# Gate, branch and output weights in split fp32r passes instead of fp32, in a macaron encoder block on eight cores

**Profiler page.** How to read it: one execution, slowest core, us unless ns; L and a number is a source line. 1 busy time by engine, 2 the same in 40 slices (tenths; PEclk the granted TensorE clock), 3 DMA queues, 4 the chain that set the end, 5 groups by cost and what they waited for, 6 DMA issues and landing times.

```text
span 1043.2 us, 12429 instructions; the slowest of 8 cores (1033.7 to 1043.2 us)
## 1 busy us (share of the span) xinstructions
PE 1002.2 (96%) x4534; PEld 803.6 (77%) x4534; DVE 758.5 (73%) x793; ACT 428.4 (41%) x672; POOL 592.1 (57%) x400
## 2 busy tenths in 40 slices
PE   4789999999999999999999999899999999999998
PEld 3658878888888888888888888678789966636887
DVE  4796669585968778685859589789995364355997
ACT  6644142333333242324333342463522347425775
POOL 2488478787887887878878878497810013000000
PEclk9899999999999999999999999999999988999999
DMA  7242012121121121121211111402413796899993
GB/s 245 68 141 94 21 41 81 41 63 59 46 76 41 41 81 41 41 81 40 78 44 61 61 41 51 141 21 75 143 52 97 230 297 215 255 279 323 337 322 126
DMA packets 33070, 119.81 MB, mean 115 GB/s; under 512 B 3681, under 2 KB 3938, under 8 KB 32882
## 3 DMA queue, kind: packets, MB, share of 16 engines
q1 hardware_dynamic: 32832, 118.87, 36.0%
q10 hardware_dynamic: 178, 0.15, 0.1%
HBM read 118.48 MB, written 0.52 MB: 114 GB/s over the span
## 4 chain that ended last, share of the span: by engine, by line
PE 78%; POOL 7%; DVE 5%; DMA 5%; issue 3%; ACT 2%; SPq 0%; ACTq 0%; POOLq 0%; DVEq 0%
PE pair L956 13%; PE pair L958 12%; PE pair L957 12%; PE pair L1038 5%; PE pair L1040 5%; PE pair L1039 5%; PE pair L909 5%; PE pair L911 5%; PE pair L910 5%; DMA raw<-in_weights 5%; PE pair L1195 2%; PE pair L1378 2%; POOL unit_los L634 1%; POOL third_lo L634 1%; DVE x L1818 1%
## 5 line engine op out<-in xcount | busy, mean ns | idle before, releaser
L956 PE MATMUL pair<-hs_hi,unit_his 128*128 128x512 f32 x616 | 244.9, 397 | 14.8 <-DVE hs_lo L1884 4.9
L958 PE MATMUL pair<-hs_hi,unit_los 128*128 128x512 f32 x616 | 242.6, 394 | 0.0
L957 PE MATMUL pair<-hs_lo,unit_his 128*128 128x512 f32 x616 | 242.4, 393 | 0.0
L1827 DVE SCALAR_TENSOR_TENSOR x<-pair,x 128x1024 f32<-128x1024 f32 x126 | 154.1, 1224 | 15.3
L735 POOL TENSOR_TENSOR unit_los<-raw,unit_his 128x512 fp32r<-128x512 f32 x101 | 141.6, 1404 | 39.2 <-ACT unit_his L731 38.4
L956 PEld LDWEIGHTS pair<-hs_hi,unit_his 128*128 128x128 f32 x616 | 117.6, 191 | 43.8 <-DVE hs_lo L1884 7.1
L958 PEld LDWEIGHTS pair<-hs_hi,unit_los 128*128 128x128 f32 x616 | 117.2, 190 | 24.9
L957 PEld LDWEIGHTS pair<-hs_lo,unit_his 128*128 128x128 f32 x616 | 117.8, 191 | 24.0
L735 POOL TENSOR_TENSOR unit_los<-keep,unit_his 128x512 fp32r<-128x512 f32 x60 | 90.8, 1514 | 27.2 <-ACT unit_his L731 27.2
L731 ACT ACTIVATE unit_his<-raw 128x512 fp32r<-128x512 f32 x101 | 63.3, 629 | 99.8 <-PE pair L958 80.6
L731 ACT ACTIVATE unit_his<-keep 128x512 fp32r<-128x512 f32 x60 | 38.0, 633 | 152.7 <-POOL keep L720 90.4
(11 more groups left out here) (465 smaller groups left out, 2025.1 us busy)
## 6 DMA issues: line engine op xcount, KB each, us to landing
raw<-in_weights SPq DMA_DIRECT2D x207, 512.0 KB, 5.5
x<-in_xrows SPq DMA_DIRECT2D x8, 512.0 KB, 12.6
x<-in_xT SPq DMA_DIRECT2D x8, 512.0 KB, 10.5
memx<-in_memT SPq DMA_DIRECT2D x1, 1024.0 KB, 6.5
out_x<-y_out SPq DMA_DIRECT2D x2, 256.0 KB, 2.2
cst<-in_constants SPq DMA_DIRECT2D x1, 257.0 KB
cols<-in_columns SPq DMA_DIRECT2D x1, 98.0 KB, 2.6
p_sw<-in_pos ACTq DMA_DIRECT2D x1, 96.0 KB
```

What stands on the lines that cost most here:

```text
L956: pe.matmul(dst, hi[:, w], hs_hi[:, i, k, :], start=k == 0 and i not in CHAINED, stop=False, skip_group_check=True)
L957: pe.matmul(dst, hi[:, w], hs_lo[:, i, k, :], start=False, stop=False, skip_group_check=True)
L958: return pe.matmul(dst, lo[:, w], hs_hi[:, i, k, :], start=False, stop=k == 3, skip_group_check=True)
L1827: dve.scalar_tensor_tensor(xs, pair[b][:, :].rearrange("p (d t) -> p d t", d=2), -0.5 if i == P7 else 0.5, xs, ALU.mult, ALU.add).then_inc ...
```

**Starting point.**

- time, median of 3 runs: 1043.17 us (1041.28 to 1044.59)
- profiled execution: 1045.16 us; span of its slowest core 1043.2 us
- spans of the eight cores: 1033.7 to 1043.2 us, granted clock 0.984 to 0.990
- busy over the span: PE 1002.2 us (96%), DVE 758.5 (73%), ACT 428.4 (41%), POOL 592.1 (57%)
- read from HBM: 118.48 MB

**Computes.**

```python
x = x + 0.5 * swiglu(rms_norm(x, ffn1_norm), ffn1_w_in, ffn1_w_out)
h = rms_norm(x, mix_norm)
(m_q, m_k, m_v, m_i, m_f, m_o, s_q, s_k, s_v, c_q, gate_pre) = split(h @ w_in)
y_a = sigmoid(m_o) * rms_norm(mlstm(silu(conv(m_q)), silu(conv(m_k)), m_v, m_i, m_f))
y_b = swa_sinks(rope(rms_norm(s_q)), rope(rms_norm(s_k)), s_v, sw_sinks)
y_c = mem_attention(rms_norm(c_q), c_k, c_v)          # c_k, c_v from 256 memory tokens
g_a, g_b, g_c = split(sigmoid(gate_pre + b_gate), 3)  # 3 x 1024 wide
merged = g_a * (y_a @ w_br_ml) + g_b * (y_b @ w_br_sw) + g_c * (y_c @ w_br_mx)
x = x + merged @ w_out                                # w_br_*: 512 x 1024, w_out: 1024 x 1024
x = x + 0.5 * swiglu(rms_norm(x, ffn2_norm), ffn2_w_in, ffn2_w_out)
```

**Modification.** The fourth block of each gate, the 12 branch blocks and the 8 output blocks become split blocks. `y_c`, `y_b`, `y_a` and the transposed gated sum `mt`, which were copied once out of their banks, are each rounded by ScalarE and then get a low part by a subtraction on VectorE. The splits of the added blocks are put into the programs of ScalarE, VectorE and GpSimd, and the waits of the loads are moved to the split instead of the matmuls.

```diff
--- before.py
+++ after.py
@@ -106,11 +106,7 @@
 
 def is_split(n):
 
-    if n < B_CQ:
-        return True
-    if B_GATE <= n < B_BR:
-        return (n - B_GATE) % 4 < 3
-    return n >= B_FFN2
+    return n < B_CQ or n >= B_GATE
 
 
 SPLIT_BLOCKS = [_b for _b in range(NB) if is_split(_b)]
@@ -122,6 +118,8 @@
 
 
 def lo_engine(n):
+    if B_BR <= n < B_FFN2:
+        return ("dve", "pool")[(n - B_BR) % 2]
     return "pool" if n < B_CQ or n < B_FFN2 and SPLIT_AT[n] % 3 == 2 else "dve"
 
 
@@ -136,7 +134,10 @@
         return SPLITS - 1 - i % SPLITS, SPLIT_BLOCKS[i - SPLITS] if i >= SPLITS else None
     i -= SPLIT_AT[B_FFN2]
     slots = SPLITS + SPLITS2
-    return (SPLITS + i) % slots, n - slots if i >= slots else B_BR - 1
+    s = (SPLITS + i) % slots
+    if i >= slots:
+        return s, n - slots
+    return s, B_BR - 1 if s >= SPLITS else max(m for m in SPLIT_BLOCKS[:SPLIT_AT[B_FFN2]] if split_index(m)[0] == s)
 
 
 
@@ -345,8 +346,8 @@
         em_.close()
         el, sb = era("left")
         gates = sb("gates", [P, NGATE, HT])
-        y_c = sb("y_c", [P, 4, P])
-        y_b = sb("y_b", [P, 4, P])
+        y_c = sb("y_c_lo", [P, 4, P], F32R)
+        y_b = sb("y_b_lo", [P, 4, P], F32R)
         eh, sb = era("left")
         h_hi = sb("h_hi", [P, KD, T], F32R)
         h_lo = sb("h_lo", [P, KD, T], F32R)
@@ -423,7 +424,6 @@
         q_mx = sb("q_mx", [P, 4, P])
         q_sw = sb("q_sw", [P, 4, P])
         q_rot = sb("q_rot", [P, 4, P])
-        h_67 = sb("h_67", [P, 2, P])
         k_win = sb("k_win", [P, WIN])
         rope_c = sb("rope_c", [P, WIN])
         rope_s = sb("rope_s", [P, WIN])
@@ -434,7 +434,10 @@
         pt_sw = sb("pt_sw", [P, SWH, P])
         ml_q = sb("ml_q", [P, 2, P])
         ks = sb("ks", [P, MLH, P])
-        y_a = sb("y_a", [P, 4, P])
+        over, sb_over = era("right")
+        y_a = sb_over("y_a", [P, 4, P])
+        over.close()
+        y_a_lo = sb("y_a_lo", [P, 4, P], F32R)
         gains = sb("gains", [P, 2])
         rq = sb("rq", [P, 12])
         m_mx, nb_mx, sum_mx, ri_mx = (sb(n, [P, MXH]) for n in ("m_mx", "nb_mx", "sum_mx", "ri_mx"))
@@ -444,8 +447,14 @@
 
         ez, sb = era("left")
         mg = sb("mg", [P, 2, HT])
-        mtmp = sb("mtmp", [P, 2, HT])
-        mt = sb("mt", [P, KD, P])
+        over, sb_over = era("left")
+        mtmp = sb_over("mtmp", [P, 2, HT])
+        over.close()
+        mt_lo = sb("mt_lo", [P, KD, P], F32R)
+        mt_hi = sb("mt_hi", [P, KD, P], F32R)
+        over, sb_over = era("left")
+        y_hi = sb_over("y_hi", [P, 3, 4, P], F32R)
+        over.close()
         h2_f = sb("h2_f", [P, KD, P])
         h2_hi = sb("h2_hi", [P, KD, P], F32R)
         h2_lo = sb("h2_lo", [P, KD, P], F32R)
@@ -565,11 +574,11 @@
         mx_by_pe, mx_by_act, mx_by_dve = sem("mx_by_pe"), sem("mx_by_act"), sem("mx_by_dve")
         sw_by_pe, sw_by_act, sw_by_dve = sem("sw_by_pe"), sem("sw_by_act"), sem("sw_by_dve")
         mx_scores, mx_turned, mx_out = ((mx_by_pe, i) for i in (1, 2, 3))
-        mx_exp, mx_pt, y_c_done = ((mx_by_act, i) for i in (1, 2, 3))
-        mx_bias, mx_prob = ((mx_by_dve, i) for i in (1, 2))
+        mx_exp, mx_pt, y_c_hi = ((mx_by_act, i) for i in (1, 2, 3))
+        mx_bias, mx_prob, y_c_done = ((mx_by_dve, i) for i in (1, 2, 3))
         sw_scores, sw_turned, sw_out = ((sw_by_pe, i) for i in (1, 2, 3))
-        sw_exp, sw_pt, y_b_done = ((sw_by_act, i) for i in (1, 2, 3))
-        sw_bias, sw_prob = ((sw_by_dve, i) for i in (1, 2))
+        sw_exp, sw_pt, y_b_hi = ((sw_by_act, i) for i in (1, 2, 3))
+        sw_bias, sw_prob, y_b_done = ((sw_by_dve, i) for i in (1, 2, 3))
         gate_done = sem("gate_done")
 
 
@@ -578,12 +587,12 @@
         ml_by_act = sem("ml_by_act")
         ml_by_dve = sem("ml_by_dve")
         kq_done, b_rows, numden, ms_done = ((ml_by_pe, i) for i in range(1, 5))
-        mq_silu, mo_done, em_copied, e_exp, den_abs, d2_ready, t_root = ((ml_by_act, i) for i in range(1, 8))
-        mq_ready, qd_ready, e_arg, sc_ready, dn_ready, t_arg, y_a_done = ((ml_by_dve, i) for i in range(1, 8))
-
-
-        gated, mt_turned, mt_ready, x2_ready, h_own_ready = (
-            sem(n) for n in ("gated", "mt_turned", "mt_ready", "x2_ready", "h_own_ready"))
+        mq_silu, mo_done, em_copied, e_exp, den_abs, d2_ready, t_root, y_a_hi = ((ml_by_act, i) for i in range(1, 9))
+        mq_ready, qd_ready, e_arg, sc_ready, dn_ready, t_arg, y_a_made, y_a_done = ((ml_by_dve, i) for i in range(1, 9))
+
+
+        gated, mt_turned, mt_rounded, mt_ready, x2_ready, h_own_ready = (
+            sem(n) for n in ("gated", "mt_turned", "mt_rounded", "mt_ready", "x2_ready", "h_own_ready"))
         ms2_ready, rms2_ready, ffn2_rs_ready, h2_turned, h2_gain, h2_hi_ready, h2_ready = (
             sem(n) for n in ("ms2_ready", "rms2_ready", "ffn2_rs_ready", "h2_turned", "h2_gain", "h2_hi_ready", "h2_ready"))
         f_silu, f_prod, f_turned, f_ut_hi, f_ut, f_out, y_ready = (
@@ -801,11 +810,11 @@
                     m = n - RAWS - RAWS2
                     sp.wait_ge(*(split_signal(m) if is_split(m) else (block_done, m + 1)))
                 elif n >= B_FFN2 + RAWS2:
-                    sp.wait_ge(block_done, B_FFN2)
+                    sp.wait_ge(*split_signal(max(m for m in range(B_OUT, B_FFN2) if raw_slot(m) == raw_slot(n))))
                 elif n >= B_FFN2 + RAWS_OWN:
 
                     for signal in (((kt_turned, 2), (ks_ready, 1)), ((kt_turned, 2), (ks_ready, 1)), (mx_scores,), (mx_out,),
-                                   (y_a_done,))[min(n - B_FFN2 - RAWS_OWN, 4)]:
+                                   (y_a_made,))[min(n - B_FFN2 - RAWS_OWN, 4)]:
                         sp.wait_ge(*signal)
                 elif n >= B_FFN2:
 
@@ -1260,13 +1269,10 @@
                     pe.matmul(dst, sel_r[:, g * P:(g + 1) * P], part, start=part is bg_hi, stop=False)
                 for b in range(4):
                     n = B_GATE + 4 * g + b
-                    pe.wait_ge(*(split_signal(n) if is_split(n) else loaded(n)))
+                    pe.wait_ge(*split_signal(n))
                     for c in range(2):
                         k = 2 * b + c
-                        if is_split(n):
-                            mm = passes(dst, o_hi[:, k, :], o_lo[:, k, :], *row_weight(n, c), False, False)
-                        else:
-                            mm = pe.matmul(dst, h_67[:, c, :], raw_of(n)[:, half(c)], start=False, stop=c == 1)
+                        mm = passes(dst, o_hi[:, k, :], o_lo[:, k, :], *row_weight(n, c), False, k == KD - 1)
                     mm.then_inc(block_done, 1)
 
             gate_group(0)
@@ -1364,7 +1370,7 @@
             pe.matmul(bank[6], ones, sqn, start=True, stop=True).then_inc(ml_by_pe, 1)
 
 
-            for i, (y, y_done) in enumerate(((y_c, y_c_done), (y_b, y_b_done), (y_a, y_a_done))):
+            for i, (y, y_done) in enumerate(((y_c, y_c_done), (y_b, y_b_done), (y_a_lo, y_a_done))):
                 pe.wait_ge(*y_done)
                 if i == 1:
                     pe.wait_ge(gate_done, NGATE)
@@ -1372,10 +1378,10 @@
                     dst = bank[(4, 0, 2)[i] + t]
                     for p in range(2):
                         n = B_BR + 4 * i + 2 * t + p
-                        pe.wait_ge(*loaded(n))
+                        pe.wait_ge(*split_signal(n))
                         for c in range(2):
                             k = 2 * p + c
-                            mm = pe.matmul(dst, y[:, k, :], raw_of(n)[:, half(c)], start=k == 0, stop=k == 3)
+                            mm = passes(dst, y_hi[:, i, k, :], y[:, k, :], *row_weight(n, c), k == 0, k == 3)
                         mm.then_inc(block_done, 1)
 
             for t in range(2):
@@ -1395,12 +1401,12 @@
             for t in range(2):
                 for p in range(4):
                     n = B_OUT + 4 * t + p
-                    pe.wait_ge(*loaded(n))
+                    pe.wait_ge(*split_signal(n))
                     for c in range(2):
                         k = 2 * p + c
                         if t == 0 and k % 4 == 0:
                             pe.wait_ge(mt_ready, k // 4 + 1)
-                        mm = pe.matmul(bank[t], mt[:, k, :], raw_of(n)[:, half(c)], start=k == 0, stop=k == KD - 1)
+                        mm = passes(bank[t], mt_hi[:, k, :], mt_lo[:, k, :], *row_weight(n, c), k == 0, k == KD - 1)
                     mm.then_inc(block_done, 1)
                     if t == 1 and p == 1:
                         turn_x2(0)
@@ -1733,12 +1739,12 @@
             act.wait_ge(*sw_turned)
             act.activation(flat(pt_sw[:, :, :]), wide[3], ACT.Copy).then_inc(sw_by_act, 1)
             act.wait_ge(*mx_out)
-            act.activation(flat(y_c[:, :, :]), bank[2], ACT.Copy).then_inc(mx_by_act, 1)
+            act.activation(flat(y_hi[:, 0, :, :]), bank[2], ACT.Copy).then_inc(mx_by_act, 1)
             act_splits(act, *G(3, 3, 4))
             act_splits(act, *G(4, 0, 3))
             gate(3)
```

(37 more changed lines are left out.)

**Predicted.** The prediction took TensorE and the weight stream, in turns, as the bound, then TensorE alone in the second feed-forward part. Gains of 7.8 and 2 us less 5.3 us added gave 4.5 us less: 1038.5 us, range 1033 to 1045.

**Outcome.** The kernel now needs 2.5% more time.

The kernel of the change takes 1069.15 us (median of 8 runs, 1067.97 to 1071.74) against 1043.27 us for the kernel before (8 runs): 1.0251 times as long, 95% interval 1.0240 to 1.0263. That is 26 us slower, and outside the range that was forecast. Executions in which the cores of one die were granted a lower clock are left out of the ratios, and as one chip granted cores 4 to 7 a lower clock in every execution, the four kernels that ran there are compared by the spans of cores 0 to 3 (the median of the four, averaged over the executions in which these four kept their clock).

A forecast was written before the change was run, and what follows sets the result against it.

The forecast's parts named there:

- What bounds the stage: Around the change, TensorE and the weight stream take turns as the bound; in the second feed-forward part TensorE alone is.
- The gain in TensorE's work, 7.8 us: Three fp32r passes replace each fp32 matmul: 4.1 us less on branches, 2.7 on output, about 1 on the last gates.
- 2 us from raw buffers that come free sooner: Raw buffers come free at the split, so the two loads on the chain shrink; counted as 2 us less.
- The added cost, put at 5.3 us: Blocks pass ScalarE, then VectorE or GpSimd, before TensorE; late gate block, y_a and transposed sum add 5.3 us in all.
- 2.5 us for one late gate block: Sixth gate's fourth block, rounded behind ScalarE's mLSTM copies and subtracted on GpSimd, holds TensorE for some 2.5 us.
- 2 us for y_a: VectorE's splits stand ahead of the reciprocal that makes y_a, so branch a hardly starts earlier; charged 2 us.
- 0.8 us for the transposed sum: Before the output matmuls, the low part of the transposed sum costs 0.8 us.
- The way to the other side: In-order splits on ScalarE and GpSimd pace branch and output blocks at over 2 us, not 1.4; about 1047 us; slower: 0.17.
- the gain of 9.8 us: The forecast savings: 7.8 us of TensorE's matmul work and 2 us of shorter loads.
- The end: The second feed-forward part, bound by TensorE alone, ends the kernel; its earlier start should reach the end whole.

**Why the prediction was wrong.**

The prediction gave 1038.5 us, 4.5 us less than before; the kernel took 1069.15 us, 1.0251 times as long. **The main cause is the work of making the low parts of the 26 added blocks: with these subtractions cut to 16 of 1,024 columns, and all else in place, the time fell from 1070.7 to 1051.4 us, 18.8 us of the 26.4 us lost by the ratios.** The added blocks are the 6 gate, 12 branch and 8 output blocks that the change splits, and "narrowed" below means cut to 16 columns. The subtractions are work for VectorE and GpSimd, which take turns at it, in a stage where VectorE also carries the chain that TensorE waits for.

- **What bounds the stage.** The prediction named TensorE and the weight stream. In the stretch from 925 to 940 us of the kernel of the change, TensorE was busy for 8.5 of 15 us and the DMA engines for 62% of the time, while VectorE was busy for 13.9 and GpSimd for 8.1. There VectorE had become the bound. Before the change it had been busy for 22 of the 45 us from 895 to 940 (6.1, 7.0 and 9.0 in the three stretches of 15 us), so 23 us were free. By an estimate from the single durations, its ten subtractions of branch and output blocks (1.2 us each) fit into that, but not the 36 us that they and GpSimd's ten (2.4 us each) take one after the other. Behind 940 us VectorE was no longer full (7.0 of 15 us up to 955); there the steps of a chain waited for each other.
- **The gain in TensorE's work, 7.8 us.** The price was right: passes start 0.23 us apart, three to a matmul, against 0.86 us for one in fp32. The gain never reached the end, since TensorE's work no longer set the pace of the stage.
- **2 us from raw buffers that come free sooner.** This did not come. A raw buffer was now free only when the subtraction of its block was done, and from 890 to 975 us the queue of loads waited for that in 62.5 of 85 us. A split also can't begin before TensorE is done with the block four back, which holds the same pair of buffers for high and low part. The stream, at 278 and 273 GB/s before, was at 245 and 205 in the stretches from 910 to 940 us.
- **The added cost, put at 5.3 us.** This is the step that failed. It had 2.5 us for one late gate block, 2 us for y_a and 0.8 us for the transposed sum, and nothing for the time in which VectorE and GpSimd make the low parts of the 20 branch and output blocks. Nor did it have the two engines hold each other up, which they do: alone, VectorE's takes 1.2 us and GpSimd's 2.4 us; side by side VectorE's took 2.5 to 3.4 us. The price of the subtractions alone was 18.8 us: 14.3 us came back when only GpSimd's 12 were narrowed, 6.2 us when only VectorE's 14 were. Of the terms that it did have, the sixth gate's sigmoid came 5.4 us late in place of 2.5. y_a was ready 17.3 us after that sigmoid in place of 7.9 (slowest cores: 923.44 against 906.18 us, before 911.77 against 903.88), while the branch stage as a whole grew by 9.4 us.
- **The output stage.** The prediction charged it with 0.8 us; it became 10.1 us longer. With the added subtractions narrowed it was still 7.8 us longer than before (27.0 against 19.2), and this is nearly the whole rest of the loss, 7.6 us. By the trace TensorE waited there for the residual sum, for 6.3 us in the narrowed kernel, and that sum stood in VectorE's program behind subtractions of the second feed-forward part. Before, these were done earlier, while the buffers for high and low parts stood empty. That this is the reason for the rest is read from the trace and was not isolated by a run. With the output blocks back in fp32, and these subtractions back in their old place, the stage took 21.1 us, so the rest is owed to the output blocks' splits in one way or the other. When the residual sum was put ahead of them, a wait of 7.0 us went and that for the second half grew from 2.8 to 4.5 us.
- **The way to the other side.** The prediction saw splits on ScalarE and GpSimd that pace every block at over 2 us, and gave 1047 us for it (by its own terms 1048, as its 5.3 us stay when the gain of 9.8 us is gone). The direction was right, the size far too small, and the engine that paces was VectorE with GpSimd and not ScalarE, which was busy for 5.7 of 15 us from 925 to 940. The branch stage took 32.7 us, 2.7 us for each of its 12 blocks, and the gates and the output stage lost as well.
- **The end.** That the second feed-forward part passes on to the end whatever its start gains or loses held: 91.1 us against 91.2 from its first SiLU.

Two rivals fell. That the two engines' stretching of each other is all: with 19 of the 20 subtractions of branch and output blocks on VectorE, none of VectorE's subtractions from 904 to 940 us was stretched, and the kernel was still 23.7 us above the one before (24.7 for the change), with VectorE busy for 14.25 of 15 us from 920 to 935. That the order in VectorE's program is all: with the gated and the residual sum ahead of the splits it was 22.4 us above. Both cures move the same work between engines or places, and gave back only some 1 and 2 of the 24.7 us; taking it away gave back most of the loss. Both cures at once, and ScalarE as the engine, were not tried. Undoing parts of the change agrees: with the gates' blocks alone split the loss was 5.0 us, with gates and branches 12.9 us. A part of the loss may have come by way of TensorE's clock, which falls after waits; no run takes it apart from the waits (the numbers stand at the end).

How the two engines share can be read in the timeline of the kernel of the change:

```profile
915.15 2.49 POOL L643 TENSOR_TENSOR fourth_lo<-raw,fourth_hi 128x1024 fp32r<-128x1024 f32 x1 [2.92 <-ACT fourth_hi L633]
916.06 2.67 DVE L643 TENSOR_TENSOR third_lo<-raw,third_hi 128x1024 fp32r<-128x1024 f32 x1 [0.67 <-ACT third_hi L633]
917.59 3.39 POOL L643 TENSOR_TENSOR unit_los<-raw,unit_his 128x1024 fp32r<-128x1024 f32 x1
918.65 3.34 DVE L2289 RECIPROCAL wvx<-wvx 128x512 f32<-128x512 f32 x1
```

GpSimd begins first and ends at 917.64. VectorE's subtraction, begun at 916.06, ends at 918.73, 1.09 us behind it. GpSimd's next one, begun at 917.59, ends at 920.98, 2.25 us behind VectorE's end. So each seems to wait for the whole of the other's instruction, and by an estimate from the single durations two blocks cost 1.2 + 2.4 = 3.6 us, 1.8 us each, where TensorE needs 1.4 us for a block (six passes, 0.23 us apart). The Trainium skill, page "SBUF — State Buffer", section "Who interferes with whom", says that a VectorE instruction with two inputs in SBUF contends with a GpSimd instruction that reads SBUF, that the pair of ports which the two engines share is an exclusive lock, and that issue order decides who blocks. The trace agrees, with the ends just given.

**What to carry to other kernels.**

Before a matmul is made cheaper by splitting its operands, add up the work that makes the parts, by engine, over the very stretch where it has to be done, with the chain's own work on that engine, and compare it with the stretch's length; VectorE at 47 and 60% there had less room than it looked. Subtractions with two SBUF operands on VectorE and on GpSimd count as one queue, not two. Cutting such work to a few columns, with all waits in place, tells what the work itself costs: here 18.8 us. Another order of it and another share between the two engines gave back 2 and 1 us. What that leaves to try is less of it, or a place for it in another stage.

**What the runs showed of the hardware.**

- Beside a GpSimd subtraction a VectorE instruction with both operands in SBUF is stretched, and one of which an operand lies in a PSUM bank is not. In the kernel of the change, while GpSimd ran from 927.47 to 930.85:

```profile
927.47 3.38 POOL L643 TENSOR_TENSOR unit_los<-raw,unit_his 128x1024 fp32r<-128x1024 f32 x1
928.51 0.68 DVE L2299 TENSOR_TENSOR mg<-gates,pair 128x512 f32<-128x512 f32 x1
929.11 0.68 DVE L2299 TENSOR_TENSOR mtmp<-gates,pair 128x512 f32<-128x512 f32 x1
929.82 1.58 DVE L2306 TENSOR_TENSOR mg<-mg,mtmp 128x512 f32<-128x512 f32 x1
```

  The two products with a bank (`pair`) take 0.68 us as ever. The sum of two SBUF tiles takes 1.58 us in place of 0.69, and ends 0.55 us after GpSimd does. Of instructions with one SBUF operand, the reciprocal took 3.34 us beside GpSimd and 3.35 us without it, but this one, begun while GpSimd ran from 909.86 to 912.23, took 1.38 us in place of 0.43:

```profile
911.13 1.38 DVE L2286 TENSOR_SCALAR wvx<-wvx 128x512 f32<-128x512 f32 x1
```

- Where TensorE waits much, its clock falls as well. From 925 to 940 us the granted clock averaged 0.74 in the kernel of the change, and passes that followed waits of 5.5 and 1.3 us started 0.43 us apart, at the lower of the two clock levels (1.2 GHz), in place of 0.23:

```profile
941.92 0.63 PE L919 MATMUL pair<-unit_los,mt_hi 128*128 128x512 f32 x1
942.34 0.63 PE L920 MATMUL pair<-unit_his,mt_lo 128*128 128x512 f32 x1
```

  Before, the same stretch was granted 1.00. How much of the 26 us this is was not measured by itself. An upper bound, as an estimate: the share of the clock that was not granted, times the span, is 13 us before (0.0125 of 1037 us, medians of the cores) and 22 us with the change (0.021 of 1063), so at most 9 us, and less where TensorE had nothing to do. With the added subtractions narrowed it is 19 us (0.018 of 1046): part of the time may have come back with the clock, and up to 6 of the 7.6 us that were left may be the clock's.
